# Zero rows on the sync queue, second token-weight part issued earlier, x loaded first, in a one-core hybrid diffusion layer

## What was changed

The zero writes leave ScalarE's queue and are issued by SP behind the ninth ring load. The `("tokw", 1)` load is issued right behind `tokw0`, ahead of seven small loads, and waits for TensorE's first modulation quarter alone. All three tiles of x are issued ahead of the modulation weights. The modulation is computed by the same matmuls in the same order, with one more step marked after its first quarter.

```diff
@@ def pe_steps():
-    s = ["vecT"] + [f"xT{t}" for t in range(NT)] + ["mod0", "modT"]
+    s = ["vecT"] + [f"xT{t}" for t in range(NT)] + ["mod0 q0", "mod0", "modT"]
@@
-        used = {("mod0", q): "mod0" for q in range(4)}
+        used = {("mod0", q): "mod0" for q in range(1, 4)}
+        used[("mod0", 0)] = "mod0 q0"
         used[("tokw", 1)] = "tok 2"
@@ sync engine
             sp.dma_start(x_sb[:, 0, :], a["x_prompt"][0]).then_inc(d_x[0], 16)
+            for q in range(2):
+                sp.dma_start(x_sb[:, 1 + q, :], a["x_sample"][0, q * P:(q + 1) * P, :]).then_inc(d_x[1 + q], 16)
             for q in range(4):
-                if q < 2:
-                    sp.dma_start(x_sb[:, 1 + q, :], a["x_sample"][0, q * P:(q + 1) * P, :]).then_inc(d_x[1 + q], 16)
                 sp.dma_start(rpiece(("mod0", q), 2048), wmod[:, 2 * q:2 * q + 2, 0:2048]).then_inc(d_ring[q], 16)
@@
             for q, (k0, k1) in enumerate(((0, 2), (2, TOKK))):
                 sp.dma_start(tokw0[:, k0:k1, :], win[:, k0:k1, 0:TOKW]).then_inc(d_tokw[q], 16)
+            load(("tokw", 1))
             sp.dma_start(kvg, a["kv_a_norm_g"].to_broadcast([P, KV_LORA])).then_inc(d_small, 16)
@@
             sp.dma_start(kpe[:, 3, :], a["cache_kpe"][0, 0]).then_inc(d_cache, 16)
-            load(("tokw", 1))
             sp.dma_start(wkvb, a["w_kv_b"][0].rearrange("(k p) n -> p k n", p=P)).then_inc(d_kvb, 16)
@@
             for key in order[6:9]:
                 load(key)
+
+            sp.wait_ge(zero_done, 4)
+            parts = SLOT_ROWS // P
+            cuts = [parts * q // 4 for q in range(5)]
+            for q, done in enumerate(d_y0 + [d_ymore]):
+                sp.dma_start(slots[cuts[q] * P:cuts[q + 1] * P, :].rearrange("(c p) n -> p c n", p=P),
+                             yTt[:, 0:D].unsqueeze(1).to_broadcast([P, cuts[q + 1] - cuts[q], D])).then_inc(done, 16)
 
             sp.wait_ge(*PE.at("QB 2"))
@@ tensor engine
-            modulation(0, B[7]).then_inc(*PE.mark("mod0"))
+            modulation(0, B[7], [0]).then_inc(*PE.mark("mod0 q0"))
+            modulation(0, B[7], [1, 2, 3]).then_inc(*PE.mark("mod0"))
@@ scalar engine, after the hT tiles
-            act.wait_ge(zero_done, 4)
-            parts = SLOT_ROWS // P
-            cuts = [parts * q // 4 for q in range(5)]
-            for q, done in enumerate(d_y0 + [d_ymore]):
-                act.dma_start(slots[cuts[q] * P:cuts[q + 1] * P, :].rearrange("(c p) n -> p c n", p=P),
-                              yTt[:, 0:D].unsqueeze(1).to_broadcast([P, cuts[q + 1] - cuts[q], D])).then_inc(done, 16)
```

## The program it belongs to

```python
m = silu(cond) @ w_mod + b_mod                    # 1024 -> 6 x 1024, read by all later stages
h = rmsnorm(x, norm1_g) * (1 + scale) + shift
q_a, kv_a, kpe, fn, gate_a, gate_f = split(h @ w_in)
#   512   256   32  512   1024    1024   columns; the first 1312 are the "token columns"
...                                               # latent attention and a Fourier mixer on fn
x = x + m[2] * ((sigmoid(gate_a) * (attn @ w_attn_o) + sigmoid(gate_f) * (fft2(fn).real @ w_fnet)) @ w_out)
h2 = rmsnorm(x, norm2_g) * (1 + m[4]) + m[3]
y = sum over each token's top 2 of 16 experts:  e_w * ((silu(h2 @ w_gate) * (h2 @ w_up)) @ w_down)
return x + m[5] * y
```

## Where the time went without the edit

| | before |
|---|---|
| median of 3 runs | 734.17 us (733.68 to 735.48) |
| profiled execution: its own time | 734.61 us |
| profiled execution: span | 732.8 us |
| mean granted TensorE clock | 0.946 of full speed |
| PE busy | 604.8 us (83%) |
| DVE busy / ACT busy | 265.1 us (36%) / 110.4 us (15%) |
| moved by DMA | 186.76 MB, 255 GB/s on average |

### Profiler output for the unedited kernel

The page is one execution under the profiler, slowest core; times in us unless marked ns, Lnnn a source line. Parts: engine busy times, 40 slices in busy tenths (PEclk is TensorE's granted clock), DMA queues, the critical chain, the costliest instruction groups (busy, mean ns, idle before and its releaser), DMA issues.

```text
span 732.8 us, 9174 instructions
## 1 busy us (share of the span) xinstructions
PE 604.8 (83%) x3069; PEld 333.7 (46%) x3070; DVE 265.1 (36%) x574; ACT 110.4 (15%) x289; POOL 26.9 (4%) x29
## 2 busy tenths in 40 slices
PE   0768998898999999999996377899999996769930
PEld 0434554454555555555444134464645463435510
DVE  1200104686475655432274411132323231213226
ACT  3101112233222222100023000001010100001002
POOL 1000000000000000000000300000000000000027
PEclk9988999999999999999999788899999999999985
DMA  8999730002535351901939679999999999999225
GB/s 329 404 405 418 293 114 1 0 0 115 228 117 211 136 206 57 400 27 53 328 140 369 263 274 383 384 378 379 376 380 389 384 388 383 373 373 396 68 83 190
DMA packets 36783, 186.76 MB, mean 255 GB/s; under 512 B 6062, under 2 KB 6602, under 8 KB 25356
## 3 DMA queue, kind: packets, MB, share of 16 engines
q1 hardware_dynamic: 33036, 172.16, 61.6%
q10 hardware_dynamic: 1984, 7.86, 2.6%
q0 software_dynamic: 1728, 6.29, 2.4%
HBM read 168.30 MB, written 18.01 MB: 254 GB/s over the span
## 4 chain that ended last, share of the span: by engine, by line
PE 64%; DMA 13%; SPq 7%; DVE 5%; issue 4%; ACT 3%; POOL 2%; DVEq 1%; POOLq 0%; ACTq 0%
PE bank L952 14%; PE bank L817 11%; PE bank L966 7%; PE bank L886 6%; DMA big<-in_w_exp_up 5%; DMA big<-in_w_in 3%; DMA big<-in_w_mod 3%; PE bank L871 3%; PE bank L873 3%; PE bank L680 2%; PE bank L651 2%; PE bank L789 2%; PE bank L682 2%; SPq L550 2%; PE bank L839 2%
## 5 line engine op out<-in xcount | busy, mean ns | idle before, releaser
L952 PE MATMUL bank<-big,work 128*64 128x256 f32 x1280 | 153.3, 401 | 26.7 <-DMA big<-in_w_exp_up 13.5
L952 PEld LDWEIGHTS bank<-big,work 128*64 128x64 f32 x1280 | 102.3, 145 | 83.3 <-issue 42.7
L817 PE MATMUL bank<-hT,big 128*128 128x384 f32 x256 | 87.0, 488 | 1.7 <-ACT big L1461 1.7
L966 PE MATMUL bank<-big,work 128*64 128x512 f32 x320 | 73.1, 598 | 13.1 <-ACT work L1534 13.1
L817 PEld LDWEIGHTS bank<-hT,big 128*128 128x128 f32 x256 | 47.7, 190 | 36.1 <-ACT big L1461 3.6
L1332 DVE COPY hT<-bank 128x512 f32<-128x512 f32 x20 | 13.8, 692 | 102.1 <-PE bank L966 102.1
L966 PEld LDWEIGHTS bank<-big,work 128*64 128x64 f32 x320 | 22.2, 136 | 51.1 <-issue 38.5
L1321 DVE TENSOR_SCALAR work<-work 128x256 f32<-128x256 f32 x20 | 5.9, 294 | 101.6 <-ACT work L1531 101.6
L886 PE MATMUL bank<-big 128*128 128x512 f32 x96 | 41.4, 592 | 0.0
L1165 DVE RECIPROCAL big<-big 128x384 f32<-128x384 f32 x16 | 40.9, 2553 | 1.2
L1323 DVE RECIPROCAL work<-work 128x256 f32<-128x256 f32 x20 | 35.1, 1753 | 1.7 <-issue 0.4
(11 more groups left out here) (203 smaller groups left out, 610.1 us busy)
## 6 DMA issues: line engine op xcount, KB each, us to landing
big<-in_w_exp_gate SPq DMA_DIRECT2D x16, 2048.0 KB, 22.5
big<-in_w_exp_up SPq DMA_DIRECT2D x16, 2048.0 KB, 26.9
big<-in_w_exp_down SPq DMA_DIRECT2D x16, 2048.0 KB, 27.2
big<-in_w_mod SPq DMA_DIRECT2D x12, 2048.0 KB, 13.1
big<-in_w_in SPq DMA_DIRECT2D x4, 2048.0 KB, 17.7
slots<-yTt ACTq DMA_DIRECT2D x3, 2048.0 KB, 28.4
slots<-hT SPq DMA_DIRECT2D x40, 128.0 KB, 22.6
work<-slots SPq DMA_DIRECT2D x38, 128.0 KB
```

The source lines that it names most:

```text
L817: i = mm(bank[:, 0:NTOK], w[:, k, c0:c0 + P], hT[:, k, :], start=(k == 0), stop=(k == KC - 1))
L952: i = mm(B[4 * w][SLOTS * g:SLOTS * (g + 1), 0:256], xeT[:, k % 4, k // 4, :], wgu[:, w, k, g * 256:(g + 1) * 256], start=(k == 0), stop=( ...
L966: i = mm(B[1][SLOTS * g:SLOTS * (g + 1), :], actT[:, f % 2, f // 2, :], wdn[:, f, g * 512:(g + 1) * 512], start=(f == 0), stop=(f == 3))
```

## On the chip

New time over old: 0.9824, so faster.

The kernel takes 723.03 us (median of 20 runs, 719.38 to 733.69) where the kernel before takes 736.36 us in its 20 runs beside it (729.49 to 740.75). The ratio is 0.9824, with a 95% interval of 0.9802 to 0.9846, which is 13.0 us on 736.36 us. The profiled execution took 722.25 us, its span is 720.4 us against 732.8 us.

A forecast was written before the change was run, and what follows sets the result against it. The prediction took the kernel around the change to be bound by the arrival of the second part of the token columns; 8.7 + 1.2 - 0.7 = 9.2 us gained, 725.0 us forecast, within 720.5 to 729.5.

The forecast's parts named there:

- What made the load slow: Second w_in part, issued at 31.65 us, takes 25.15 us because 7.5 MB of zeros share DMA engines full until 56.8.
- When the load lands: Second w_in part issued at about 20 us, 5 us for 2 MB, landed near 43 us, wanted at about 48.
- The zeros at their new place: Zero writes behind the third token tile, from about 92 us, done by about 125 us, before the Fourier output needs them.
- x first: Modulation: loading x first does not help, since the last modulation quarter has the same bytes ahead of it.
- given back: Modulation's last quarter and first token products may run slower after TensorE waits between quarters: 0.7 us allowed as loss.
- 8.7 us for the wait: First token tile: TensorE's whole 8.7 us standstill after five chunks, for the second w_in part, goes.
- slow restart: First product pair after the wait takes 2.07 us, the same pair later 0.86 us; 1.2 us of this goes.
- Everything later passes the gain on: After the token stage: all later work waits on TensorE's progress, so the 9.2 us gain passes on.
- The way to a slower end: Expert stage: clock lowered from 0.92 to 0.88 would lose 14 us, about 739 us; slower was given 0.03.

## Afterwards

### Why the prediction was right, and which terms were too small

The main cause of the 13.0 us gained (723.03 against 736.36 us, ratio 0.9824 with an interval of 0.9802 to 0.9846) is a wait of TensorE that has gone. In the first token tile it stood still at the sixth of eight contraction chunks for the second part of w_in: 8.7 us in one trace of the kernel before and 10.2 us in another. With the change no such wait is left. When it was put back by hand, by issuing that load only once TensorE had finished the fifth chunk, the wait was 7.4 us and the kernel took 735.99 us. Beside it the kernel before took 735.74 us and the whole change 722.75 us.

- **What made the load slow.** The prediction held that 7.5 MB of zeros share the DMA engines with a load of 2 MB that was issued too late. It was right in both halves, but either half alone takes the wait away. With the zeros alone moved, the load still issued at 31.6 us took 14.8 us instead of 25.15 us and landed at 46.4 us, just as TensorE came to it and with no margin, and the kernel took 724.77 us. With the zeros at their old place and the load issued at 19.4 us, it landed at 46.2 us and the kernel took 725.71 us. The gains of the two parts do not add up: with both the kernel took 722.75 us in the same group of runs, 2.0 and 3.0 us less, with runs that overlap. The Trainium skill, page "DMA: Bandwidth & Descriptors", section "Queues, rings and completion order", says that each DMA engine takes turns between the queues it has work for, packet by packet. The traces agree in that both queues moved data in the same stretch (next point), and the load in the one took 25.15 us with the zeros in the other and 14.8 us without; that the turns go by packets, no run here shows.
- **The share of the zeros.** From 32 to 56 us of the kernel before, SP's queue (q1 below), which has the load, moved 5.03 MB and the queue with the zeros (q10) 4.72 MB, 53.0% and 47.9% of the 16 engines: the zeros took about half. This is the DMA view of that stretch (queue, kind: packets, MB, share of 16 engines):

```profile
q1 hardware_dynamic: 2000, 5.03, 53.0%
q10 hardware_dynamic: 1184, 4.72, 47.9%
```

- **When the load lands.** Forecast were an issue at about 20 us and a landing near 43 us, 5 us ahead of need; measured were 19.6 and 43.4 us, and a need at 49.1 us.
- **The zeros at their new place.** Forecast: written from about 92 us, landed by about 125 us, nothing waits for them. Measured: issued from 92.3 to 95.5 us, each landed within 23.7 us of its issue, so by 119.2 us at the latest. The 28.4 us that the prediction gave the zeros under load is a median of three of the four writes; the longest took 35.9 us. From the end of the third token tile to the last query product it took 65.2 us before and 65.2 or 63.5 us after.
- **x first.** Forecast: no gain, and 0.7 us given back from TensorE's pauses between modulation quarters. The pauses came (4.6 us in two, where there had been one of 1.3 us). In two of four traces with x first the last modulation quarter then ran in 3.64 instead of 1.92 us, 1.7 us lost on the path; in none of the four traces with x in its old order did it. That cost is smaller than the scatter of the rest: with x put back in its old order the kernel took 725.14 us and was no faster than the whole change.
- **The sum.** Forecast were 8.7 us for the wait, 1.2 us for the slow restart behind it and 0.7 us given back, 9.2 us in all; the measured gain is 13.0 us (11.3 to 14.6 by the interval). Two pairs of traces show the gain up to the end of the third token tile, 9.5 us in the first and 13.9 us in the second. The restart was priced too small in both, by its first product pair alone. The products behind it were slow too: from the restart the next two chunks took 6.23 us in the first trace of the kernel before and 7.35 us in the second, against 4.40 us for two chunks at full clock, so the restart costs 1.8 to 2.95 us. The wait was read off a single execution; it was 8.7 us there and 10.2 us in the other. The term given back was too small for the first pair: the first two chunks of the changed kernel took 7.45 us, those of the kernel before 6.20 us. With these the pairs close: 8.7 for the wait, 1.8 for the restart and 0.3 for an earlier start, less 1.25 for slower first chunks, make 9.5 us; 10.2 for the wait, 2.95 for the restart, 0.58 for an earlier start and 0.13 for faster first chunks make 13.9 us. So in the first pair two errors of about 0.6 us cancel, and its 9.5 us lie near the forecast partly by luck.
- **The time.** The forecast time of 725.0 us missed by 2.0 us, the forecast gain by 3.8 us. The difference is luck of the starting point: the forecast was counted from 734.17 us, the median of three runs of the kernel before, and its 20 runs have 736.36 us.
- **Everything later passes the gain on.** No trace shows a loss of it. The first pair gained a further 3.2 us between the gate loads of the twelfth and the sixteenth expert, which is no more than executions differ by: the changed kernel took 64.8 us for that stretch in one and 68.3 us in another, and the kernel before 68.0 and 69.8 us.
- **The way to a slower end.** The prediction's risk was that the shift lowers the clock of the expert stage to 0.88. It did not come about: 0.91 was granted instead of 0.92, and TensorE was busy for 305.8 us instead of 305.7 us.

Two things stay open. The traces pair by pair give 9.5 and 13.9 us up to the end of the third token tile, 11.7 us on average, and with two traces of either kernel it can't be said whether the rest of the 13.0 us is scatter. It may not be. Behind that point the three traces with a wait for w_in (two of the kernel before, one with the wait put back) took 631.4, 632.3 and 634.8 us, and the five without it 628.5 to 632.1 us, 3.0 us less on average; no run separates a cause for this. And why single executions of the kernel before took as little as 720.91 us was not traced.

### What to carry to other kernels

Where a bulk write that nobody needs for a long time and a load that the next matmul waits for meet on full DMA engines, move the write behind the load, or issue the load as soon as the first part of its slot is free: either alone may do, and then their gains do not add, but see how much margin it leaves. Read the size of a DMA wait from more than one execution, and price a restart by all products until their duration is the usual one again, not by the first. An operand that is made ready earlier than the weights that it is needed with brought nothing here but pauses of the engine.

### What the runs showed of the hardware

TensorE's clock, which has the two levels 1.2 and 2.4 GHz, came out differently for the same work at the same place. With the zeros moved alone, the stretch from 36 to 48 us, in which the first token products run, was granted 1.00 (the higher level throughout). In the whole change with x in its old order it was granted 0.77, although PE was busy for all 12 us in either. The two stretches (busy us of each engine, granted clock, DMA share, GB/s), first the zeros alone, then x in its old order:

```profile
36.00:48.00 12.00, 12.00 (x34) 6.17 (x33) 1.60 (x6) 1.72 (x5) 0.00 (x0) 1.00 0.86 331
```

```profile
36.00:48.00 12.00, 12.00 (x26) 5.87 (x26) 2.09 (x7) 2.21 (x7) 0.00 (x0) 0.77 0.91 350
```

PE had been idle for 0.8 and 2.1 us ahead of these products in both, and from 17 to 36 us it had been busy for 14.2 us at 1.00 in the one and 13.9 us at 0.96 in the other. The first two chunks took 4.5 us in the one and 7.4 us in the other, nearly 3 us for the same matmuls in the same order; what decided it stays open. The Trainium skill, page "TensorE: Matmul & The Clock Gate", section "What's actually happening", says that the same kernel can show a different number of slow products from one execution to the next; these runs agree: the whole change had 7.5 us for these two chunks in one trace and 6.1 us in the other.
